# Two branch projections of a hybrid attention / DeltaNet block on eight cores: fp32 products of 256 columns replaced by three fp32r products of 512

### What is the reference?

```python
p = h @ w_in
(sb_q, sb_k, sb_v, sb_z, dn_q, dn_k, dn_v, dn_z, dn_b, dn_a, merge_sb, merge_dn) = jnp.split(p, IN_SPLITS, axis=-1)
...
o_sb = from_heads(stick_breaking_attention(qa, ka, va)) * jax.nn.silu(sb_z)
...
o_dn = (rms_norm(o_dn, dn_norm_g) * jax.nn.silu(z_dn)).reshape(B, S, DN_WIDTH).astype(x.dtype)
y = (jax.nn.sigmoid(merge_sb) * (o_sb @ w_branch_sb)
     + jax.nn.sigmoid(merge_dn) * (o_dn @ w_branch_dn))
out = y @ w_out
return x + gate[:, None] * out
```

### What was edited?

Both branch projections become three fp32r products: high part by high part, high by low, and low by high. Each matmul takes 512 columns (two weight blocks) in place of 256. The weights of the branches are split on the chip: ACT casts a block of 128x2048 to fp32r (`wb_hi`, into the slots of the merge units 8 to 11), DVE subtracts it from the block and writes the low part over the block itself (`wb_lo`). The stationary operands are split too: `dn_hi`/`dn_lo`, `z_hi`/`z_lo`. PSUM banks are laid out anew (`b_bank(j, i)`: one bank for 512 columns of one branch), so `merge_dn` takes two instructions of 512 columns in place of four of 256. The four output weight blocks move to the slots 10 and 11 and two new ones, 12 and 13, in the place of `kT`; their loads wait for later units than before.

```diff
-        OWN_AT = (112, 120, 32, 40, 188, 196, 138, 146, 154, 162, 0, 8)
+        OWN_AT = (112, 120, 32, 40, 188, 196, 138, 146, 154, 162, 0, 8, 88, 96)
+        wb_lo = [place(f"wb_lo{j}", OWN_AT[i], [P, 2, KT, CHUNK], F32R) for j, i in enumerate((0, 4))]
+        wb_hi = [place(f"wb_hi{j}", OWN_AT[i], [P, 2, KT, CHUNK], F32R) for j, i in enumerate((6, 8))]
+        z_hi = place("z_hi", 28, [P, PAIRS, P], F32R)
+        z_lo = place("z_lo", 30, [P, PAIRS, P], F32R)
...
-        SLOTS = (0, 1, 2, 3, 0, 1, 4, 5, 6, 7, 8, 9, 10, 11, 0, 1, 4, 5, 6, 7, 8, 9)
+        SLOTS = (0, 1, 2, 3, 0, 1, 4, 5, 6, 7, 8, 9, 10, 11, 0, 1, 4, 5, 10, 11, 12, 13)
...
-            if loads(o) > 1:
+            if SLOTS[o] >= 12:
+                sp.wait_ge(own_mm, B0)
+                sp.wait_ge(own_in[slot(o)], 16)
+            elif loads(o) > 1:
...
             if pair == PAIRS - 1:
-                pe.wait_ge(o_hi, DN_KEPT)
+                pe.wait_ge(o_lo, 1)
...
+        def low_turned(dve):
+            dve.wait_ge(o_hi, DN_KEPT)
+            nc.vector.tensor_tensor(flat(dn_lo[:]), bank(6), flat(cast(dn_hi[:])), ALU.subtract).then_inc(o_lo, 1)
...
+        def high_gated(act, part):
+            at, z_ = z_part(part)
+            act.wait_ge(og_ok, part + 1)
+            nc.scalar.copy(z_hi[:, at], z_).then_inc(o_hi, 1)
+
+        def low_gated(dve, part):
+            at, z_ = z_part(part)
+            dve.wait_ge(o_hi, DN_KEPT + part)
+            nc.vector.tensor_tensor(z_lo[:, at], z_, cast(z_hi[:, at]), ALU.subtract).then_inc(o_lo, 1)
+
+        def split_hi_branch(act, n):
+            o = B0 + n
+            act.wait_ge(own_in[slot(o)], 16 * loads(o))
+            act.wait_ge(own_mm, 12 if n > 1 else 10)
+            nc.scalar.copy(wb_hi[n // 2][:, n % 2], own_w[slot(o)][:]).then_inc(wb_hi_ok, 1)
+
+        def split_lo_branch(dve, n):
+            dve.wait_ge(wb_hi_ok, n + 1)
+            nc.vector.tensor_tensor(wb_lo[n // 2][:, n % 2], own_w[slot(B0 + n)][:], cast(wb_hi[n // 2][:, n % 2]),
+                                    ALU.subtract).then_inc(wb_lo_ok, 1)
...
-            for k in range(a, a + tiles_):
-                t = nc.tensor.matmul(b_cols(n, i), turned(i, k), own_w[slot(B0 + n)][:, PAIRS * i + k, :],
-                                     start=k == 0, stop=k == PAIRS - 1, skip_group_check=True)
+            for k in range(a, a + tiles_):
+                for w in (wb_hi[j], wb_lo[j]):
+                    nc.tensor.matmul(b_bank(j, i), hi[:, k, :], w[:, :, PAIRS * i + k, :], start=k == 0 and w is wb_hi[j],
+                                     stop=False, skip_group_check=True)
...
+        def branch_low(pe, j, part):
+            i, a, tiles_ = PARTS[part]
+            lo = dn_lo if i else z_lo
+            pe.wait_ge(o_lo, part + 1)
+            for k in range(a, a + tiles_):
+                t = nc.tensor.matmul(b_bank(j, i), lo[:, k, :], wb_hi[j][:, :, PAIRS * i + k, :], start=False,
+                                     stop=k == PAIRS - 1, skip_group_check=True)
...
+        def branch_last(pe):
+            for j in range(2):
+                branch_high(pe, j, 2)
+            for j in range(2):
+                branch_low(pe, j, 2).then_inc(sb_mm, 1)
...
+                if h in (3, 4):
+                    split_hi_branch(act, 2 * h - 6)
                 for o in chunks_at(h)[1:]:
                     keep_own(act, o)
+                if h in (3, 4):
+                    split_hi_branch(act, 2 * h - 5)
...
+            for part in (1, 2):
+                high_gated(act, part)
...
+                if h in (4, 5):
+                    split_lo_branch(dve, 2 * h - 8)
+                    split_lo_branch(dve, 2 * h - 7)
...
                 if h == SBH - 1:
+                    low_turned(dve)
                     gate_heads(dve, 1)
...
-            for n in range(NM):
-                merge_dn(dve, n)
+            low_gated(dve, 1)
+            for j in range(2):
+                merge_dn(dve, j)
             gate_heads(dve, 2)
+            low_gated(dve, 2)
```

More of the change, by code:

```diff
@@ L205, in hybrid_block @@
         r = Region(72, 104)
-        dnoT = r("dnoT", [P, PAIRS, P])
+        dn_hi = r("dn_hi", [P, PAIRS, P], F32R)
         y = r("y", [P, 2, D])
         yT = r("yT", [P, KT, P])
-        res = r("res", [P, D])
+        dn_lo = r("dn_lo", [P, PAIRS, P], F32R)
+        res = place("res", 20, [P, D])
         yr = place("yr", 74, [P, 2, D], F32R)
@@ L1695, in hybrid_block @@
         NO = F0 + NM
-        own_in = [sem(f"own_in{i}") for i in range(len(OWN_AT))]
+        own_in = [sem(f"own_in{i}") for i in range(12)]
+        own_in += own_in[2:4]
         hown_ok = sem("hown_ok")
+        wb_hi_ok, wb_lo_ok, o_lo = sem("wb_hi_ok"), sem("wb_lo_ok"), sem("o_lo")
         own_mm, own_ok = sem("own_mm"), sem("own_ok")
@@ L1717, in loads @@
         def loads(o):
-            return SLOTS[:o + 1].count(SLOTS[o])
+            return SLOTS[:o + 1].count(SLOTS[o]) + (SLOTS[o] >= 12)
         def load_own(sp, o):
@@ L1994, in keep_gated @@
             act.wait_ge(o_mm, DN_TURNED)
[L1995 to L2003, removed]
+            nc.scalar.copy(flat(dn_hi[:]), bank(6)).then_inc(o_hi, 1)
+        def low_turned(dve):
+            dve.wait_ge(o_hi, DN_KEPT)
+            nc.vector.tensor_tensor(flat(dn_lo[:]), bank(6), flat(cast(dn_hi[:])), ALU.subtract).then_inc(o_lo, 1)
@@ new lines, in z_part @@
+        def z_part(part):
+            _, a, n = PARTS[part]
+            return slice(a, a + n), zraw[:, 0, P * a:P * (a + n)].rearrange("p (k q) -> p k q", q=P)
+        def high_gated(act, part):
[6 more added lines that the diff above has]
+            nc.vector.tensor_tensor(z_lo[:, at], z_, cast(z_hi[:, at]), ALU.subtract).then_inc(o_lo, 1)
@@ L2004, in branch, with b_bank, branch_high @@
+        def b_bank(j, i):
+            return bank(2 * j + i)
+        def branch_high(pe, j, part):
             i, a, tiles_ = PARTS[part]
[L2005 to L2008, removed]
+            hi = dn_hi if i else z_hi
+            pe.wait_ge(o_hi, DN_KEPT + part)
             for k in range(a, a + tiles_):
-                t = nc.tensor.matmul(b_cols(n, i), turned(i, k), own_w[slot(B0 + n)][:, PAIRS * i + k, :],
-                                     start=k == 0, stop=k == PAIRS - 1, skip_group_check=True)
@@ L2032, in merge_dn, with branch_first @@
+        def branch_first(pe, j):
+            branch_high(pe, j, 1)
+            branch_low(pe, j, 1)
+        def branch_last(pe):
[3 more added lines that the diff above has]
+                branch_low(pe, j, 2).then_inc(sb_mm, 1)
+        def merge_dn(dve, j):
+            two = slice(2 * CHUNK * j, 2 * CHUNK * (j + 1))
+            dve.wait_ge(own_mm, B0 + j + 1)
             dve.wait_ge(own_ok, B0)
-            dve.wait_ge(z_mm, SBH)
@@ L2044, in merge_sb @@
-            nc.vector.tensor_tensor(out_, out_, y[:, 1, two], ALU.add).then_inc(y_ok2, 1)
+            dve.wait_ge(sb_mm, j + 1)
+            link(dve, dve_chain, nc.vector.tensor_tensor(y[:, 0, two], b_bank(j, 0), merges[:, 0, two], ALU.mult))
+            nc.vector.tensor_tensor(y[:, 0, two], y[:, 0, two], y[:, 1, two], ALU.add).then_inc(y_ok2, 1)
         def y_cols(n):
@@ L2148, in pe_end @@
                     values(pe, h // 2)
-            for n in range(NM):
-                branch_dn(pe, n)
+            for j in range(2):
+                branch_dn(pe, j)
             values(pe, PAIRS - 1)
[L2152 to L2155, removed]
+            for j in range(2):
+                branch_first(pe, j)
+            branch_last(pe)
             flip_merged(pe, 0)
```

27 lines of the change are left out of this document (8 added, 19 removed).

### What did one profiled run look like?

One profiled execution on the slowest core, in us unless ns is written; L12 is line 12 of the kernel. 1 busy time (PEld: TensorE's weight loads), 2 busy tenths in 40 slices (PEclk: granted clock), 3 DMA queues, 4 the chain that ended last, 5 costly groups with the idle time before them and its releaser, 6 DMA issues.

```text
span 425.3 us, 7425 instructions; the slowest of 8 cores (416.7 to 425.3 us)
## 1 busy us (share of the span) xinstructions
PE 403.7 (95%) x3076; PEld 349.9 (82%) x3076; DVE 259.0 (61%) x463; ACT 180.8 (43%) x363; POOL 0.2 (0%) x4
## 2 busy tenths in 40 slices
PE   5879999999999899999999999999989999989997
PEld 5647677899898789898799899999878888877785
DVE  1437749999695988999746533434466846343121
ACT  2437666569696874303153422211146633232010
POOL 0000000000000000000000000000000000000000
PEclk9979999999999999999999999999999999999888
DMA  7999940120230318665291226064199999950001
GB/s 174 281 304 324 311 129 2 44 106 2 99 101 0 101 47 279 169 207 192 101 187 24 103 54 244 2 207 191 35 330 316 317 324 323 340 193 0 2 12 37
DMA packets 27412, 66.03 MB, mean 155 GB/s; under 512 B 15730, under 2 KB 17778, under 8 KB 21876
## 3 DMA queue, kind: packets, MB, share of 16 engines
q1 hardware_dynamic: 27380, 65.57, 48.2%
HBM read 57.70 MB, written 7.87 MB: 154 GB/s over the span
## 4 chain that ended last, share of the span: by engine, by line
PE 84%; DMA 5%; DVE 4%; ACT 4%; SPq 2%; issue 1%; ACTq 0%
PE psum L238 15%; PE psum L239 14%; PE psum L240 14%; PE psum L1769 12%; DMA ada<-ada 5%; PE psum L2070 4%; PE psum L246 4%; PE psum L2010 4%; PE psum L1280 2%; PE psum L1302 2%; PE psum L348 2%; PE psum L1316 2%; PE psum L1894 1%; PE psum L1959 1%; PE psum L1073 1%; PE psum L905 1%
## 5 line engine op out<-in xcount | busy, mean ns | idle before, releaser
L238 PE MATMUL psum<-kv_hi,hhi 128*128 128x256 f32 (+1 forms) x256 | 76.7, 300 | 0.5 <-issue 0.5
L239 PE MATMUL psum<-kv_lo,hhi 128*128 128x256 f32 (+1 forms) x256 | 72.3, 282 | 0.0
L240 PE MATMUL psum<-kv_hi,hlo 128*128 128x256 f32 (+1 forms) x256 | 72.3, 282 | 0.0
L1769 PE MATMUL psum<-own_w,hown 128*128 128x256 f32 x224 | 53.3, 390 | 1.1 <-ACT merges L1789 1.1
L238 PEld LDWEIGHTS psum<-kv_hi,hhi 128*128 128x128 f32 x256 | 48.5, 189 | 3.9 <-issue 3.4
L1769 PEld LDWEIGHTS psum<-own_w,hown 128*128 128x128 f32 x224 | 42.1, 194 | 8.6 <-issue 3.3
L239 PEld LDWEIGHTS psum<-kv_lo,hhi 128*128 128x128 f32 x256 | 48.6, 190 | 0.0
L240 PEld LDWEIGHTS psum<-kv_hi,hlo 128*128 128x128 f32 x256 | 48.5, 189 | 0.0
L238 PE MATMUL psum<-hhi,w3hi 128*128 128x512 f32 (+1 forms) x96 | 35.2, 366 | 0.3 <-issue 0.3
L240 PE MATMUL psum<-hhi,w3lo 128*128 128x512 f32 (+1 forms) x96 | 34.1, 355 | 0.0
L239 PE MATMUL psum<-hlo,w3hi 128*128 128x512 f32 (+1 forms) x96 | 34.0, 354 | 0.0
(11 more groups left out here) (260 smaller groups left out, 724.6 us busy)
## 6 DMA issues: line engine op xcount, KB each, us to landing
own_w<-wown SPq DMA_DIRECT2D x22, 1024.0 KB, 13.6
ada<-ada SPq DMA_DIRECT2D x8, 1024.0 KB, 13.8
xt<-xT SPq DMA_DIRECT2D x8, 512.0 KB, 12.9
kv_raw<-wkv SPq DMA_DIRECT2D x4, 1024.0 KB, 6.2
w3raw<-wdn SPq DMA_DIRECT2D x8, 512.0 KB, 4.1
adagb<-adag SPq DMA_DIRECT2D x8, 512.0 KB, 4.2
kv_scratch<-rowbuf SPq DMA_DIRECT2D x4, 1024.0 KB, 7.7
m_scratch<-inv SPq DMA_DIRECT2D x2, 1024.0 KB, 4.6
```

The costliest lines, as they stand in the source:

```text
L238: nc.tensor.matmul(out_, lh, rh, start=first, stop=False, skip_group_check=True)
L239: nc.tensor.matmul(out_, lh, rl, start=False, stop=False, skip_group_check=True)
L240: return nc.tensor.matmul(out_, ll, rh, start=False, stop=last, skip_group_check=True)
L1769: t = nc.tensor.matmul(own_cols(o), hown[:, kt, :], own_w[slot(o)][:, kt, :], start=kt == 0, stop=kt == KT - 1, skip_group_check=True)
```

### What were the times without the change?

| | us |
|---|---|
| device time, median of 3 runs | 424.75 |
| lowest, highest | 424.44, 424.79 |
| the profiled execution's own time | 427.04 |
| its span on the slowest core (core 1), first to last instruction | 425.3 |
| spans of the eight cores | 416.7 to 425.3 |
| PE busy (matmuls), share of the span | 403.7 (95%) |
| DVE busy | 259.0 (61%) |
| ACT busy | 180.8 (43%) |
| DMA moved | 66.03 MB |

### What was predicted before the run?

The last stage is bound by PE passes and PE's clock: the branch stretch falls from 17.22 to 14.14 us, splits and loads hidden, so 424.75 - 3.1 = 421.6 us. Own range 420.7 to 422.7; with rivals (a) and (b), 418.0 to 423.2.

### Faster or slower?

New time over old: 0.989, so faster.

The changed kernel takes **420.50 us** (median of 6 runs, 419.19 to 421.52) against 424.77 for the kernel before, beside it: ratio 0.989, interval 0.9859 to 0.9922, so faster by 4.3 us, 1.0%. The forecast was 421.6, range 418.0 to 423.2. The profiled execution took 419.19 us, with a span of 417.3 on its slowest core, core 2.

What follows compares the result with a forecast made beforehand.

Steps and rivals of the forecast that it cites:

- The price of a pass: Branch projections on PE: an fp32r pass of 512 columns costs 0.227 us at full clock, 0.272 at the lowered clock.
- Rival (d): Branch passes dearer than forecast: gain gone at 0.315 us a pass, 429.5 us at the bound of 0.417; chance 0.03.
- The sum at the full clock: Branch stretch with every pass at full clock: 15.33 us before, 12.74 after, so 2.6 less.
- With the clock falling at 390 as now: Branch stretch on core 1, clock lowered from 390 us on: 17.22 us becomes 14.14, 3.1 less.
- Rival (a): Die 0's clock does not fall, or only later, in the final stage: 6.8 us less, 418.0; chance 0.12.
- at another place than about 390: Sign of being wrong: die 0's clock falls elsewhere than about 390 us; no size given.
- Rival (b): Both dies run the whole final stage at the lowered clock: 1.9 us less, 422.8; chance 0.08.
- The chain's end: Last passes and merge: 47 of 48 passes on the chain, first merge half freed by the last but one.
- The splits: Weight splits on ACT (7.6 us) and DVE (9.2) all hide, with 1.06 us left ahead of the last scan.
- Rival (c): Last scan on DVE waits for the low part: 4.7 us lost against 3.1 gained, 426.4; chance 0.06.
- Rival (e): Part of the cover fails, ACT late by some 3 us in all: 424.7, no change; chance 0.07.
- The activation splits and the output weights: `dn_lo`, `z_lo` and casts hide behind PE passes; output weights land by 398.2, wanted at about 401.6: cost nothing.

Runs made afterwards that it cites:

- the run with 16 fewer: Changed kernel without the products of the activations' high part and `wb_lo`, 32 passes in place of 48, all splits still made; ratio 0.9877.
- its second profile: Kernel before, run once more with no edit; ratio 1.0003.
- the run with the low parts twice: Changed kernel with low parts 2 and 3 of the weights made twice on DVE, ahead of the last scan; ratio 1.0093.
- the other two: Changed kernel, no edit, measured twice more beside the kernel before, in two other groups; ratios 0.9978 and 0.9939.
- the third profile: Profile of the changed kernel, no edit, from its third measurement; ratio 0.9939 to the kernel before.
- the run with the old passes: Changed kernel with splits, moved loads and new banks kept, but branch products as 32 fp32 matmuls of 256 columns; ratio 1.0033.
- the new order: Changed kernel with all passes of column half 0 finished ahead of half 1, so its merge runs under half 1; ratio 0.9972.

### Why was the prediction right, and where it missed?

The sign came out, for the reason named: PE passes on the path that sets the end. The size came out in part by luck. By its steps:

- **The price of a pass: right.** Forecast 0.227; after, core 2 starts eight from 387.23 to 388.81, 0.226 apart, and the run with 16 fewer gives 0.226. The two reads of 256 columns, 8 KB apart, cost nothing extra. Rival (d) falls. The Trainium skill (TensorE: Matmul & The Clock Gate, "Back-to-back issue gap") gives 216 ns for an isolated matmul of 512 columns at the full clock. The rows here, with a weight load for each pass, lie 10 ns above that.
- **The sum at the full clock: 2.6 forecast, 2.24 measured.** The term that was mis-sized is the number of passes times their price without the ends of a run of passes. The delta half was put at 5.45; on core 2 the first pass starts at 384.38, the second 0.31 later, and `values` at 390.04: 5.66. The attention half was put at 5.39; it starts at 391.93 and the merge at 397.48: 5.55. That is 0.37 together. From the start of the merge to the first transpose of `y` both kernels take the same 1.47 (core 5 before, core 2 after).
- **"With the clock falling at 390 as now", 3.1 in place of 2.6: wrong.** The fall of die 0 to 0.81 was taken for a trait of the kernel from one profile. The kernel before runs at 1.00 there in its second profile, with the same median. Rival (a) had the condition right, and its 6.8 wrong for the same reason: nothing is gained from a fall that the kernel does not have as a rule. The prediction had named a fall "at another place than about 390" as a sign of being wrong, and it came: to 0.50, behind the merge. Rival (b) is borne out by die 0 of the first profile alone among the profiles: in no later one does a die take the 17.46 us that the output projection took there. The Trainium skill (TensorE: Matmul & The Clock Gate, Part 1) says to budget 1.95 GHz for sustained dense matmuls on all cores; among the profiles only that die shows it (0.81).
- **The chain's end: missed.** The forecast saw that 47 of 48 passes lie on the chain, "because the first half of the merge is freed by the last but one", and priced only the pass. It also read the chain as an unbroken run of PE work up to the last residual, where nothing else waits; the rows of DVE and ACT at 402.33 to 404.60 stand in between. After the change less of the merge lies under passes: PE waits 1.28 us for DVE in place of 0.65. The merge ends no later for it, but some cores then run 1.65 us longer, part of the output projection being at 0.50. The prediction listed no such wait. The counts above, with the wait shortened, filled and, in the kernel before, lengthened, show that this wait is its cause.
- **The splits: right.** Four casts of 1.89 to 1.91 us; low parts in pairs of 4.48 and 4.49. The narrowest place on ACT, ahead of `keep_own` behind cast 0, was forecast with 0.08 us to spare and has 0.18. The cover ahead of the last scan was forecast at 1.06 and is 1.23, and the scan is released by `stick`, as the prediction wanted to see. Rival (c) was underpriced: the run with the low parts twice shows that the lateness costs clock too. Rival (e) falls: with 0.18 left ahead of that `keep_own`, and 0.84 or more ahead of the next ones on core 2, ACT does not hold PE up, and PE's wait ahead of the delta half is 1.03 to 1.07 on every core in the first profiles of both kernels.
- **The activation splits and the output weights: right.** No pass behind `values` waits on either.
- **The number itself.** 421.6 against 420.5 leaves 1.1. The passes explain 2.24 of the 4.3 in the first measurement; the other two gave 0.9 and 2.7. By the passes alone it would be 424.75 - 2.24 = 422.5; so that the first measurement lies this near the forecast, and below it, is in part luck, and the 0.9 of the second would have missed the range, whose upper end is a gain of 1.55. What carries the rest is not shown; the profiles differ in when the cores come into the last stage and in the wait for `vrows`, both by more than 1 us between executions of the same kernel.

What stays open: why, with the same wait of 1.28 us, the clock falls on some cores of an execution and not on others, and on none in the third profile; what makes `vrows` land late in some executions; and whether the rest of the change costs the 0.3% that the run with the old passes gives.

### What carries over to other kernels?

Count the passes on the path, take their price from a row of the same form elsewhere in the trace, and then ask what the last of them releases: a faster stage that frees its successor in one piece at the end turns work that ran under it into a wait. Before a lowered clock in one profile goes into a sum, look at a second profile of the same kernel. And a step that is hidden with 1.2 us to spare should be tried with its cost doubled, since the price beyond the cover can be higher than the delay.

### What was not expected of the hardware?

- A wait of PE of little more than 1 us can cost more behind it than it lasts. At the merge: 0.65 to 0.83 us of waiting, no core of 28 fell (the kernel before, second profile, and die 1 of the first; fp32 in the new frame; the new order); 1.27 to 1.29 us, 17 of 48, about 1.65 us each; 1.51 us, 4 of 8. Ahead of the delta half 4.35 to 4.38 us brought all 8 down. A wait of 1.03 to 1.07 us stands there on every core of the other twelve profiles, and one core of these 96 fell to 0.50 behind it: core 5 of the fp32 run in the new frame took 8.83 us for passes that take 7.14.
- With ten 128x128 transposes in the wait, 1.25 us of useless work, the clock stayed up on all sixteen cores of two profiles (in one of them the wait was shorter as well). The Trainium skill (TensorE: Matmul & The Clock Gate, "Loop structure matters more than you think") counts a copy out of PSUM by DVE among what leaves the clock up, where the next matmuls follow immediately. At this merge they do not, PE waits 1.28 us for DVE, and on some cores the clock fell.
- fp32r passes of 256 columns cost 0.12 us each, with a new weight load for each of them; an fp32 matmul of 256 columns costs 2 x 0.221.
